# First mixture of experts: experts' rows stored to device memory and fetched per token at the end

### What does this kernel compute?

```python
def moe_swiglu(h, router_w, wg, wu, wd):
    ...
    top_val, top_idx = lax.top_k(logits, TOP_K)
    gates = jax.nn.softmax(top_val, axis=-1)
    combine = jnp.sum(jax.nn.one_hot(top_idx, N_EXPERTS, dtype=jnp.float32) * gates[..., None], axis=1)
    out = jnp.zeros_like(t)
    for e in range(N_EXPERTS):
        he = jax.nn.silu(t @ wg[e]) * (t @ wu[e])
        out = out + (combine[:, e:e + 1].astype(t.dtype) * he) @ wd[e]
```

### What does the change do?

- Stored rows: after an expert's last `down`, ACT copies its outputs to `ysb` as before, and then itself issues four DMAs (32 partitions x 3 x 256 values, 96 KB each) that store them to `y_rows`, a tensor in device memory. The next copy to `ysb` waits for them (`y_stored`).
- Gone: `scatter` (nine times 24 products), the six transposes in `gather` (nine times), ACT's two copies in `turned` (nine times), the weighted selection on DVE (18 instructions), DVE's `add` (18 instructions), and GpSimd's two memsets.
- Row numbers: 17 small DVE instructions (`rows_of_tokens`) work out from the router's results which two rows each token needs, once, behind the first gather's copy.
- The end: when the last store has landed (`y_kept`), GpSimd issues four indirect DMAs of 128 rows of 4 KB, and DVE adds each, times its gate, to `res` (four instructions of 128 x 1024). `res_half` now tells of the first 128 tokens.
- The context's key projection waits no longer for `res_ready`: three of its four quarters wait for their weights alone, the fourth for `y_kept`.

```diff
                     for k in range(KC):
-                        chain(ps[:, 5 + k // 4, (k % 4) * C1:(k % 4 + 1) * C1],
-                              [(xnA[:, t, k * P:(k + 1) * P], m_G[:, t, 0:C1]) for t in range(NT)])
-                    for t in range(NT):
-                        for r in range(3):
-                            i = 3 * t + r
-                            to = ps[:, 7, i * P:(i + 1) * P] if i < 4 else ps[:, 1 + i, 4 * C1:512]
-                            last = nc.tensor.transpose(to, un_Gc[:, t, r, :, :].rearrange("p q s -> p (q s)"), ident)
+                        last = chain(ps[:, 5 + k // 4, (k % 4) * C1:(k % 4 + 1) * C1],
+                                     [(xnA[:, t, k * P:(k + 1) * P], m_G[:, t, 0:C1]) for t in range(NT)])
...
                     up(0)
-                    scatter(e, b)
                     for j in range(1, U1):
...
-            pe.wait_ge(*at("res_ready", 4))
-            for m in range(4):
+            for m in (1, 2, 3, 0):
+                if m == 0:
+                    pe.wait_ge(*at("y_kept", 1))
...
             routed_units(copy1)
-            done(V.memset(lams[:, 7:8], 0.0), "res_ready")
+            for t in range(NT):
+                for i, g_ in enumerate((g1_, g2_)):
+                    ve.wait_ge(*at("yback%d%d" % (t, i), 16))
+                    last = V.scalar_tensor_tensor(res[:, t, :], yback[i][:, t, :], g_[:, t:t + 1], res[:, t, :], ALU.mult, ALU.add)
...
-                        turned(e + 1, 1 - b)
                         ac.wait_ge(*at("m1_dn", n0 + U1))
+                        ac.wait_ge(*at("y_stored", 64 * (R * E1 + e) + 64))
                         act(ysb[:, 0:3 * S], flat[:, 3 * 512:3 * 512 + 3 * S], ACT.Copy).then_inc(inc("m1_y"), 1)
+                        ac.wait_ge(*at("m1_y", R * E1 + e + 1))
+                        for q in range(4):
+                            ac.dma_start(y_units[R * E1 + e, q], ysb[32 * q:32 * q + 32, 0:3 * S].rearrange("p (r n) -> p r n", r=3))\
+                                .then_inc(inc("y_stored"), 16)
...
+            po.wait_ge(*at("yrow_ready", 1))
+            po.wait_ge(*at("y_kept", 1))
+
+            def fetched(rows_, **limit):
+
+                for t in range(NT):
+                    for i in range(2):
+                        c = NT * i + t
+                        po.indirect_dma_start(yback[i][:, t, :], None, rows_, bass.IndirectOffsetOnAxis(ap=yrow_i[:, c:c + 1], axis=0), **limit)                            .then_inc(inc("yback%d%d" % (t, i)), 16)
```

More of the change, by code:

```diff
@@ L763, in down @@
                         pe.wait_ge(*at("m1_aT", n0 + j + 1))
-                        if j == 0:
-                            pe.wait_ge(*at("m1_added", (R * G_ + e) * 2 + 2))
+                        if j == 0 and (x == "x" or e):
+                            pe.wait_ge(*at("m1_y", R * E1 + e))
                         d_ = ring[:, s_, :].rearrange("p (k n) -> p k n", k=4)
@@ L1511, in gathered, with rows_of_tokens @@
                     copy(xgT[:, b, 0:KC * C1].rearrange("p (k c) -> p k c", k=KC)).then_inc(inc("m1_xg"), 1)
[L1513 to L1518 removed]
+                def rows_of_tokens():
+                    for i, (o_, e_) in enumerate(((oh1, i1_), (oh2, i2_))):
+                        o_ = o_[:, :, 0:E1]
+                        done(V.tensor_tensor(o_, o_, rank[:, :, 0:E1], ALU.mult))
+                        done(V.tensor_reduce(r12[:, i, :], o_, AX.X, ALU.add))
+                        done(V.tensor_scalar(yrow[:, i, :], e_, float(C1), float(64 * C1), ALU.mult, ALU.add))
+                        done(V.tensor_tensor(yrow[:, i, :], yrow[:, i, :], r12[:, i, :], ALU.add))
+                        for k in range(1, ROUNDS1):
+                            done(V.tensor_scalar(o4[:, 0:NT], r12[:, i, :], k * C1 - 0.5, float((E1 - 1) * C1), ALU.is_gt, ALU.mult))
+                            done(V.tensor_tensor(yrow[:, i, :], yrow[:, i, :], o4[:, 0:NT], ALU.add))
+                    done(V.tensor_copy(yrow_i[:, :], yrow.rearrange("p i t -> p (i t)")), "yrow_ready")
                 up_ = flat[:, 0:3 * S].rearrange("p (r m n) -> p r m n", r=3, m=2)[:, :, 1, :]
@@ L2214, in routed_units @@
                         units_round("x", r)
+                        ac.wait_ge(*at("y_stored", 64 * E1 * (r + 1) + 64))
+                ac.sem_inc(sem("y_kept"), 1)
             def pairs_round(x, R):
@@ L2358, in _ @@
             functions(LN)
-            norm(5, res, [("res_ready", 4)] * 2, False)
+            norm(5, res, [("res_half", 4), ("res_ready", 4)], False)
             functions(LN)
-            norm(6, res, [("res_half", 4), ("res_ready", 5)])
+            norm(6, res, [("res_half", 5), ("res_ready", 5)])
             gained(hTx, gA, "hT_act", mod[:, 0:8, 0])
@@ L2507, in _ @@
             functions(LN)
-            norm(7, res, [("res_half", 5), ("res_ready", 6)])
+            norm(7, res, [("res_half", 6), ("res_ready", 6)])
             gained(hTx, gM, "hT_act", mod[:, 24:32, 0])
@@ L2518, in _ @@
             functions(LN)
-            norm(8, res, [("res_half", 6), ("res_ready", 7)], False)
+            norm(8, res, [("res_half", 7), ("res_ready", 7)], False)
         @block.gpsimd
@@ L2544, in _ @@
             po.dma_start(wba[:, :, :], ins["w_in_2"][0, :, 2048:2064].rearrange("(k p) n -> p k n", p=P)).then_inc(inc("wba_in"), 16)
-            po.wait_ge(*at("pool_y", 4))
-            G.memset(ysb, 0.0)
-            G.memset(un_GcT[:, 1, :, :], 0.0).then_inc(inc("m1_zeroed"), 1)
             po.dma_start(alog, ins["dn_a_log_2"][0].rearrange("a b -> (a b)")[None, :].to_broadcast([P, 8])).then_inc(inc("dt_in"), 16)
             po.dma_start(dtb, ins["dn_dt_bias_2"][0].rearrange("a b -> (a b)")[None, :].to_broadcast([P, 8])).then_inc(inc("dt_in"), 16)
+            po.wait_ge(*at("yrow_ready", 1))
+            po.wait_ge(*at("y_kept", 1))
+            def fetched(rows_, **limit):
+                for t in range(NT):
+                    for i in range(2):
+                        c = NT * i + t
+                        po.indirect_dma_start(yback[i][:, t, :], None, rows_, bass.IndirectOffsetOnAxis(ap=yrow_i[:, c:c + 1], axis=0), **limit)                            .then_inc(inc("yback%d%d" % (t, i)), 16)
+            fetched(y_rows[0:E1 * C1, :], bounds_check=E1 * C1 - 1, oob_is_err=False)
+            rounds = po.value_load(rounds_i[0][0:1, 0:1], min_val=1, max_val=ROUNDS1)
+            with po.If(rounds > 1):
+                for t in range(NT):
+                    for i in range(2):
+                        po.wait_ge(*at("yback%d%d" % (t, i), 16))
+                fetched(y_rows)
             def offs(s_, d, l):
```

75 lines of the change are left out of this document (27 added, 48 removed).

### What did one profiled run look like?

How to read it: one execution, slowest core, us unless ns; L and a number is a source line. 1 busy time by engine, 2 the same in 40 slices (tenths; PEclk the granted TensorE clock), 3 DMA queues, 4 the chain that set the end, 5 groups by cost and what they waited for, 6 DMA issues and landing times.

```text
span 2564.8 us, 52222 instructions
## 1 busy us (share of the span) xinstructions
PE 2414.3 (94%) x24282; PEld 1574.9 (61%) x24282; DVE 644.9 (25%) x1217; ACT 355.7 (14%) x566; POOL 157.3 (6%) x145
## 2 busy tenths in 40 slices
PE   7979998999999999999999889899999699999996
PEld 5647776756666665666666679895778444444443
DVE  1640002201011110101010366742543322222223
ACT  2220101100000000000000333213242100000001
POOL 2000000000000000000000024520220100000000
PEclk9989999999999999999999889999999799999998
DMA  8693424699999999999999100022123589999994
GB/s 313 224 333 133 143 103 145 227 393 369 393 368 393 369 371 393 370 393 369 393 370 385 58 1 1 1 99 99 66 99 109 198 321 398 399 399 399 399 399 185
DMA packets 274312, 678.53 MB, mean 265 GB/s; under 512 B 5907, under 2 KB 9454, under 8 KB 269870
## 3 DMA queue, kind: packets, MB, share of 16 engines
q1 hardware_dynamic: 271664, 669.01, 69.5%
q0 software_dynamic: 2112, 6.04, 0.7%
q10 hardware_dynamic: 318, 0.10, 0.0%
HBM read 674.08 MB, written 1.05 MB: 263 GB/s over the span
## 4 chain that ended last, share of the span: by engine, by line
PE 72%; DMA 9%; SPq 8%; DVE 7%; ACT 3%; issue 1%; DVEq 0%; ACTq 0%; POOLq 0%
PE ps L656 22%; PE ps L755 20%; PE ps L770 9%; SPq L607 6%; DMA ring<-in_moe_wd 5%; PE ps L840 4%; PE ps L1036 3%; PE ps L855 2%; DMA ring<-in_w_exp_up 2%; ACT arena L2142 2%; PE ps L828 1%; SPq L519 1%; PE ps L1178 1%; PE ps L1341 1%; PE ps L1346 1%
## 5 line engine op out<-in xcount | busy, mean ns | idle before, releaser
L755 PE MATMUL ps<-ring,arena 128*32 128x256 f32 x10752 | 590.6, 379 | 1.1 <-DVE arena L1814 1.1
L755 PEld LDWEIGHTS ps<-ring,arena 128*32 128x32 f32 x10752 | 348.0, 110 | 233.7 <-issue 2.7
L656 PE MATMUL ps<-hT,ring 128*128 128x256 f32 (+1 forms) x1728 | 417.8, 402 | 10.4 <-issue 6.8
L656 PEld LDWEIGHTS ps<-hT,ring 128*128 128x128 f32 x1728 | 335.2, 195 | 95.9 <-issue 49.1
L2142 ACT ACTIVATE arena<-ps 128x256 f32<-128x256 f32 (+4 forms) x254 | 135.3, 558 | 1759.4 <-PE ps L755 781.6
L770 PE MATMUL ps<-ring,arena 128*32 128x256 f32 x5376 | 300.5, 379 | 1.7 <-DMA ring<-in_moe_wd 1.6
L770 PEld LDWEIGHTS ps<-ring,arena 128*32 128x32 f32 x5376 | 173.7, 110 | 117.8 <-DMA ring<-in_moe_wd 3.4
L840 PE MATMUL ps<-ring,arena 128*64 128x512 f32 x768 | 171.6, 601 | 15.6 <-DMA ring<-in_w_exp_up 12.8
L1531 DVE TENSOR_TENSOR arena<-arena,ps 128x384 f32<-128x384 f32 x56 | 31.0, 554 | 586.4 <-ACT arena L2142 586.4
L656 PE MATMUL ps<-arena 128*128 128x128 f32 (+1 forms) x1064 | 130.8, 283 | 11.0 <-DVE arena L1572 3.6
L656 PEld LDWEIGHTS ps<-arena 128*128 128x128 f32 x1064 | 126.5, 198 | 16.0 <-ACT arena L2142 3.8
(11 more groups left out here) (365 smaller groups left out, 1967.1 us busy)
## 6 DMA issues: line engine op xcount, KB each, us to landing
ring<-in_moe_wg SPq DMA_DIRECT2D x56, 2048.0 KB, 12.5
ring<-in_moe_wu SPq DMA_DIRECT2D x56, 2048.0 KB, 17.5
ring<-in_moe_wd SPq DMA_DIRECT2D x56, 2048.0 KB, 19.0
ring<-in_w_exp_gate SPq DMA_DIRECT2D x24, 2048.0 KB, 23.1
ring<-in_w_exp_up SPq DMA_DIRECT2D x24, 2048.0 KB, 19.9
ring<-in_w_exp_down SPq DMA_DIRECT2D x24, 2048.0 KB, 18.8
ring<-in_w_in SPq DMA_DIRECT2D x14, 2048.0 KB, 9.2
ring<-in_w_ada SPq DMA_DIRECT2D x12, 2048.0 KB, 13.5
```

Of the source, the lines that this page charges most:

```text
L656: last = mm(outp, l, r, start=(i == 0), stop=(i == n - 1))
L755: last = mm(o_, x_[:, k, 32 * r:32 * r + 32], gu[:, :, k, :, q, :], start=(k == 0), stop=(k == KC - 1))
```

### How long did it take before?

| | |
|---|---|
| time, median of 3 runs | 2564.65 us (2563.71 to 2566.11) |
| the profiled execution | 2566.54 us, its span 2564.8 us |
| granted TensorE clock, mean over the span | 0.973 of full |
| PE busy | 2414.3 us (94%) |
| DVE, ACT, POOL busy | 644.9, 355.7, 157.3 us |
| DMA | 678.53 MB, mean 265 GB/s |
| the first mixture's products | 477.6 to 1413.8 us of the span |

### What was predicted before the run?

Weight loads, not PE, were taken to set the 116.6 us expert period; -0.8 - 1.6 + 1.5 + 3.4 + 4.3 = +6.8 us gave 2571.5 us against the median. The forecast's own range was 2565 to 2578.

### What happened to the run time?

About level: a run takes 0.45% more time than it did.

| | before | after |
|---|---|---|
| time, median | 2564.22 us (2561.79 to 2570.80, 6 runs) | 2577.49 us (2571.92 to 2579.76, 6 runs) |
| ratio to before, 95% interval | | 1.0045 (1.003 to 1.006) |
| the profiled execution, its span | 2566.54, 2564.8 us | 2577.21, 2575.0 us |
| mean granted TensorE clock | 0.973 | 0.972 |
| PE busy | 2414.3 us | 2388.3 us |

The changed kernel is 0.45% slower, about 11.5 us by the ratio; forecast were +6.8, in a range up to 2578, so the time lies near the range's upper end. PE has 26 us less to do, and the time is longer all the same.

What follows compares the result with a forecast made beforehand.

Steps and rivals of the forecast that it cites:

- steps 1 to 3: Loop: removing scatter saves PE 1.55 us and transposes 0.82, but loads set the pace, so seven experts gain 0.
- PE's pace: Rival in the loop: PE sets the pace, 2.37 us gained in each of eight experts, 2549 us; chance 0.07.
- step 3: First seven experts: gain 0, as back-to-back loads keep `down(6)` 100.9 us behind `up(0)`'s end; PE waits instead.
- step 4: First gather's transposes leave the path, -0.8 us; the last expert, waiting for no DMA at `down(6)`, gains -1.6.
- step 5: Stores of 0.39 MB per expert in the thin DMA stretch: 0.2 us spill in each of seven experts, +1.5.
- The rival with +7: Rival in the loop: stores delay weights by 1 us per expert, 2577 us; chance 0.09, shared with late fetches.
- step 6: PE's new waits in the loop: two of seven drop its clock, 1.7 us each, +3.4.
- The rival in which every wait does: Rival in the loop: all seven waits drop PE's clock, +11.9 in place of +3.4, 2580 us; chance 0.10.
- step 8: Behind the last expert: stores, fetches and additions delay the transposes 1.1 us, half clock costs 3.2; +4.3, bounds +1.5 to +10.

Runs made afterwards that it cites:

- e1: Changed kernel with 24 unneeded scatter-shaped products behind each `up(0)` of the first mixture and six transposes per gather put back; 2576.00 us, ratio 1.0049.
- e2: Changed kernel with the down weights of an expert's second unit issued ahead of its third unit's gate and up weights; 2562.28 us, ratio 0.9993.
- e4: Changed kernel with each store cut to one partition (3 KB) and the end's rows fetched from the down weights instead; 2574.32 us, ratio 1.0038.
- e12: Changed kernel with the rebuilt end of e9 but its own order of loads, without the moved load; 2564.72 us, ratio 0.9999.
- e8_two: e5 with the first seven experts' rows fetched during the last expert and one row per token behind the last store; 2564.78 us, ratio 1.0004.
- e10: e9 with 12 unneeded products on PE ahead of the transposes in the tail; 2557.97 us, ratio 0.997.
- e6: e2 with 20 unneeded products on PE ahead of the transposes in the tail; 2565.37 us, ratio 0.9998.
- e5: e2 with the next stage's weights, except the first two blocks, held back until the fetched rows have landed; 2560.29 us, ratio 0.9979.
- e9: e8_two with the early fetch moved from the last expert's start to behind its `down(4)`; 2558.78 us, ratio 0.9977.

### Why was the prediction right or wrong?

- *What bounds the loop (steps 1 to 3)*: right, and shown. `up(0)`'s end to `down(6)` stayed at 100.9 us, waits of 1.40 to 1.50 us (forecast 1.7 to 1.9) and a gap of 1.20 us (forecast 1.1 to 1.3) appeared, and e1 puts the PE work back at no cost that can be told. PE's pace, the rival, is out. PE's saving, where it counts, was 2.18 us per expert and not 2.37: the transposes took 0.65 off the path.
- *What I left unsaid in step 3*: "the loads in between are back to back with or without an early PE" holds for the order of loads that is there. I had read the thin stretch, and that the load in flight ended with it, but took it for a fact of the DMA engines. It was a fact of SyncE's order, and one moved load made the gain appear (e2).
- *First gather and last expert (step 4)*: the last expert, from one `down(6)` to the next, took 1404.78 - 1289.73 = 115.05 us against 116.26, so -1.2 for -1.6. The -0.8 of the first gather lies ahead of the first `up(0)`, which came 0.9 us earlier; but that start lies between 473.7 and 477.6 us across the kernels here, so this is not shown.
- *Stores (step 5)*: 0.3 us in all at most (e1, e4, e12) for +1.5. The thin stretch took their bytes, 0.44 MB of them seen in it. The rival with +7 is out.
- *Clock (step 6)*: one wait of seven dropped it, 1.7 us, for two; in the three profiled executions of this loop (after, e4, e12) one of 21 waits of 1.37 to 1.52 us. The rival in which every wait does is out: the Trainium skill's rule (TensorE: Matmul & The Clock Gate, HAM oscillation — how this bites in real kernels) describes longer waits than these, and waits of 1.4 to 1.5 us here nearly never had that effect, while the 5.95 us of e8_two did, and so did 2.1 and 2.9 us in the tail (e10, e6).
- *The tail (step 8)*: right in its mechanism, and the term of the sum that was mis-sized. Forecast were +1.1 for the start of the transposes, and +3.2 behind; measured are +6.4 and +3.7. In the order of the chain: the last store landed at T + 9.4, not 6.0; 2.6 us was the landing of a store with idle queues, and 384 to 397 GB/s of weights flowed here; with quiet queues it landed at T + 6.1 (e5), near the forecast. GpSimd's first issue came 1.2 us behind that, not 0.5. Its issues stood 1.33 us apart (1.0 busy and 0.3 between), not 0.92. So the last was issued at T + 14.6, not 9.2. It landed at T + 20.4, 5.8 us later, which I had nearly right at 6.2. The last addition ended at T + 21.9 (forecast 16.7), and the norms took 10.5 us to the transposes. The measured +10.1 lies just above the term's upper bound of +10. The chosen value leaned on rows taken under other loads, and on a pitch of issues that no row showed.
- *The Trainium skill's price of a GpSimd DMA* (DMA: Bandwidth & Descriptors, Anatomy of one DMA — SWDGE (gpsimd) path) would have made the fetches 3.2 us each by its figure; here they took 4.9 to 5.8 us (4.4 to 5.6 with quiet queues, e5 and e9), so the row was the better guide.
- *The sum*: -0.9 + 1.1 + 6.4 + 3.7 = +10.2 in the profiled execution, for +6.8. The part up to T was forecast at +2.5 and measured at +0.2 (stores 1.2 and clock 1.7 too dear, the last expert's gain 0.4 too large); tail and half clock were 5.8 too low. The sign was right. That the total stayed in the range is partly luck: the two misses cancelled in part, and the time is half a microsecond from the range's end.

### What carries over to other kernels?

Where a load closes each period, as here, work taken off an engine turns into wait; look then for a stretch in which the DMA engines are thin, and ask which queued load could legally start there but stands behind one that can't. A round trip through device memory at the end of a stage costs the sum of its hand-overs, issues and landings at the load that the queues then carry, so price it with rows taken under that load, hold back what isn't needed yet, and do early whatever doesn't depend on the last piece. A transfer moved earlier needs a place that is free; in a full queue it cost its own length here (5.95 us for 2 MB), and the clock behind the wait on top.

### What did the runs show of the hardware?

- Four stores of 96 KB took ACT 1.77 to 3.42 us to issue with the queues full (e1_filler the least, the changed kernel the most), and 1.77 us with them quiet (e5_hold). Whatever the issue took, the fourth landed 9.2 to 9.4 us behind T with full queues (after, e1, e2, e6), and at 6.1 us in e5_hold.
- Four indirect fetches in a row at the end were issued 1.29 to 1.38 us apart in every execution, with the queues full or not. The fetches behind the last store landed 4.5 to 6.9 us behind their issue with full queues, and 3.9 to 5.6 us with held weights.
- PE's unexplained wait ("issue") behind the mixture's register load and branch was 5.66 to 5.84 us in the seven kernels with full queues, and 2.84 to 3.33 us in the five with stores and held weights.
- A DMA share of 0.40 over 4 us in a stretch whose oldest load lands only at its end still had room for a whole 2 MB load. It was worth nearly 10 us over seven experts (922.0 us in e2_order against 931.2 in e12_tail and 931.5 in e4, all without a clock drop in the loop).
